# Head norms of a retention and attention trunk: squares in two fp32r parts, head sums in two fp32r passes

## The edit

VectorE copies each unit's squares to an fp32r tile `sq_high` (in the place of `misc`), and writes the difference to `sq_low` (in the place of the squares themselves). TensorE sums the two parts with an fp32r `mean_head`, two matmuls for each half of the tokens. VectorE's order inside a body changes, it waits for `f_saved` ahead of the queries' bodies, and a semaphore `mean_ready` covers the new constant.

```diff
@@ -128,23 +128,24 @@
             [("out_stage", [P, 8, S], F32)],
             [("ada_first", [P, 2 * KT, S], F32)])
         (z_hi, z_lo), (stage, cosT, sinT), (_, wf_hi, wf_lo), (_, q2_first, k2_first), (
-            _, rq_first, rk_first, rv_first) = region(
+            _, rq_first, rk_first, rv_first), (_, sq_low) = region(
             32 * 1024,
             [("z_hi", [P, 4, S], F32R), ("z_lo", [P, 4, S], F32R)],
             [("stage", [P, 6, S], F32), ("cosT", [P, S], F32), ("sinT", [P, S], F32)],
             [("under_stage", [P, 6, S], F32), ("wf_hi", [P, KT, P], F32R), ("wf_lo", [P, KT, P], F32R)],
             [("above_first", [P, 6, S], F32), ("q2_first", [P, S], F32R), ("k2_first", [P, S], F32R)],
             [("above_ret", [P, 4, S], F32), ("rq_first", [P, 2, HALF], F32), ("rk_first", [P, 2, HALF], F32),
-             ("rv_first", [P, 4, RET_DV], F32)])
+             ("rv_first", [P, 4, RET_DV], F32)],
+            [("above_sq", [P, 4, S], F32), ("sq_low", [P, 2, S], F32R)])
         w_raw = sb("w_raw", [P, 2, 2048])
         w_hi = sb("w_hi", [P, 2, 2048], F32R)
         w_lo = sb("w_lo", [P, 2, 2048], F32R)
-        (misc,), (q1_first, k1_first) = region(
-            20 * 1024, [("misc", [P, 5, S], F32)], [("q1_first", [P, S], F32R), ("k1_first", [P, S], F32R)])
+        (misc,), (sq_high,), (q1_first, k1_first) = region(
+            20 * 1024, [("misc", [P, 5, S], F32)], [("sq_high", [P, 2, S], F32R)], [("q1_first", [P, S], F32R), ("k1_first", [P, S], F32R)])
         low_tiles = sb("low_tiles", [P, 2, S])
         ident = sb("ident", [P, P])
         mean_all = sb("mean_all", [P, P])
-        mean_head = sb("mean_head", [P, P])
+        mean_head = sb("mean_head", [P, P], F32R)
         one_col = sb("one_col", [P, 1])
         ident_b = sb("ident_b", [P, P], BF16)
         mask_b = sb("mask_b", [P, P], BF16)
@@ -230,7 +231,7 @@
         gate_k_s, gate_q_s = scratch("gate_k_s", (FOX_HEADS, 6, S)), scratch("gate_q_s", (FOX_HEADS, 4, S))
 
 
-        const_step, const_ready = sem("const_step"), sem("const_ready")
+        const_step, const_ready, mean_ready = sem("const_step"), sem("const_ready"), sem("mean_ready")
         small_loaded, pos_loaded, wf_loaded = sem("small_loaded"), sem("pos_loaded"), sem("wf_loaded")
         stage_dma = [sem(f"stage_dma{i}") for i in range(8)]
         w_loaded = [sem(f"w_loaded{i}") for i in range(2)]
@@ -250,6 +251,7 @@
         angle_ready, trig_done = sem("angle_ready"), sem("trig_done")
         rot_done = sem("rot_done")
         hsq_ready, hsum_full = sem("hsq_ready"), sem("hsum_full")
+        hsq_high_done, hsq_low_done = sem("hsq_high_done"), sem("hsq_low_done")
 
         hvar_ready, hrstd_done = sem("hvar_ready"), sem("hrstd_done")
         hn_done = sem("hn_done")
@@ -380,6 +382,7 @@
             for n in range(2):
                 sp.dma_start(ada_first[:, 4 * n:4 * n + 4, :],
                              in_w(w_ada[0])[:, 4 * n:4 * n + 4, 0:D]).then_inc(ada_first_loaded[n], 16)
+            sp.wait_ge(mean_ready, 1)
             load_pair(0, 0, in_pair(ret_w_in, 0), first=True)
             for n in range(4):
                 sp.dma_start(ada_first[:, 8 + 2 * n:10 + 2 * n, :],
@@ -1028,10 +1031,12 @@
 
             nc.vector.memset(one_col[:], 1.0).then_inc(d_free, 1)
             nc.vector.memset(neg_max[:], 0.0).then_inc(hn_done, 2)
-            chain(nc.vector.memset(mean_head[:], 0.0))
-            nc.vector.memset(mean_head[0:64, 0:64], 1.0 / FOX_DH)
-            nc.vector.memset(mean_head[64:128, 64:128], 1.0 / FOX_DH)
+            plain = w_raw[:, 0, 0:P]
+            chain(nc.vector.memset(plain, 0.0))
+            nc.vector.memset(plain[0:64, 0:64], 1.0 / FOX_DH)
+            nc.vector.memset(plain[64:128, 64:128], 1.0 / FOX_DH)
             chain(nc.vector.memset(mean_all[:], 1.0 / D))
+            nc.vector.tensor_copy(mean_head[:], plain).then_inc(mean_ready, 1)
             dve.wait_ge(vec_ps, 2)
             nc.vector.tensor_copy(bias_a[:], bank[7][:, 0:112]).then_inc(vec_sb, 1)
             nc.vector.tensor_copy(vec[:], bank[7][:, 128:195]).then_inc(vec_sb, 1)
@@ -1298,14 +1303,28 @@
                     dve.wait_ge(qk_hi_done, u + (j + 1))
                     TT(stage[:, j, :], stage[:, j, :], qk_hi[:, j % 2, :].bitcast(F32), ALU.subtract)\
                         .then_inc(qk_lo_done, 1)
+                def split_squares(u, j):
+                    dve.wait_ge(hsq_ready, u + (j + 1))
+                    nc.vector.tensor_copy(sq_high[:, j % 2, :], stage[:, T_SLOT + j % 2, :]).then_inc(hsq_high_done, 1)
+                    dve.wait_ge(hsq_high_done, u + (j + 1))
+                    TT(sq_low[:, j % 2, :], stage[:, T_SLOT + j % 2, :], sq_high[:, j % 2, :].bitcast(F32),
+                       ALU.subtract).then_inc(hsq_low_done, 1)
                 with dve.Fori(0, trips) as i:
+                    u = i * 4 + u_base
                     prep(i * 2 + (w_base + 1), 1)
+                    split_squares(u, 0)
+                    split_squares(u, 1)
                     prep(i * 2 + (w_base + 2), 0)
-                    for j in (0, 2):
-                        apply(i * 4 + u_base, j)
-                        apply(i * 4 + u_base, j + 1)
-                        low(i * 4 + u_base, j)
-                        low(i * 4 + u_base, j + 1)
+                    apply(u, 0)
+                    apply(u, 1)
+                    split_squares(u, 2)
+                    low(u, 0)
+                    low(u, 1)
+                    split_squares(u, 3)
+                    apply(u, 2)
+                    apply(u, 3)
+                    low(u, 2)
+                    low(u, 3)
 
             H16 = FOX_HEADS
             for t in (wf_hi, wf_lo):
@@ -1335,6 +1354,7 @@
             chain(TS(vec[:, QG:QG + 1], vec[:, QG:QG + 1], float(FOX_DH) ** -0.5, None, ALU.mult))
             for j in range(2):
                 dve.wait_ge(stage_dma[T_SLOT + j], T_FQ)
+            dve.wait_ge(f_saved, 160)
             head_norms(2, W_FQ, A_FQ, 8, QG)
 
             def row_max(h, t):
@@ -1792,13 +1812,14 @@
 
             def head_sums(u, j):
 
-                pe.wait_ge(hsq_ready, u + (j + 1))
+                pe.wait_ge(hsq_low_done, u + (j + 1))
                 if j >= 2:
                     pe.wait_ge(hvar_ready, u + (j - 1))
                 for hf in range(2):
-                    cols = slice(hf * HALF, (hf + 1) * HALF)
-                    m = MM(pair[2 + j % 2][:, cols], mean_head[:], stage[:, T_SLOT + j % 2, cols], start=True, stop=True)
+                    MM(pair[2 + j % 2][:, half(hf)], mean_head[:], sq_high[:, j % 2, half(hf)], start=True, stop=False)
+                    m = MM(pair[2 + j % 2][:, half(hf)], mean_head[:], sq_low[:, j % 2, half(hf)], start=False, stop=True)
                 m.then_inc(hsum_full, 1)
+            pe.wait_ge(mean_ready, 1)
             for i in range(2):
                 in_body(i, W_FK, A_FK, lambda j: head_sums(i * 4, j), 2, sums_between(2) if i == 0 else None)
             pe.wait_ge(wf_lo_done, 1)
```

## What the kernel has to compute

```python
def rms_norm(x, gain):
    xf = x.astype(jnp.float32)
    y = xf * lax.rsqrt(jnp.mean(xf * xf, axis=-1, keepdims=True) + EPS)
    return (y * gain.astype(jnp.float32)).astype(x.dtype)

# shared_kv
    k = rms_norm(k.reshape(B, S, FOX_HEADS, FOX_HEAD_DIM), k_norm_gain)
# fox_mixer
    q = rms_norm(q.reshape(B, S, FOX_HEADS, FOX_HEAD_DIM), q_norm_gain)
```

## Baseline

| what | value |
|---|---|
| time, median of three runs | 3185.62 us (3181.11 to 3187.04) |
| the profiled execution's own time | 3181.77 us |
| its span | 3180.2 us |
| TensorE (PE) busy | 3114.9 us, 98% of the span |
| VectorE (DVE) busy | 1307.7 us, 41% |
| ScalarE (ACT) busy | 859.9 us, 27% |
| share of the chain of waits on PE | 90% |
| L1800, head sums: 64 records, one each | 590/592/697 ns (min/median/max) |
| L975, low part of a weight pair on DVE | 2291 ns each |
| L581, gate-row transfers: issue to landing | 2.2/3.0/5.6 us (min/median/max) |
| longest wait of PE for L975, between 1640 and 2100 us | 2.8 us |

### One profiled run, no edit

How to read it: one execution, slowest core, us unless ns; L and a number is a source line. 1 busy time by engine, 2 the same in 40 slices (tenths; PEclk the granted TensorE clock), 3 DMA queues, 4 the chain that set the end, 5 groups by cost and what they waited for, 6 DMA issues and landing times.

```text
span 3180.2 us, 34529 instructions
## 1 busy us (share of the span) xinstructions
PE 3114.9 (98%) x13726; PEld 2489.8 (78%) x13726; DVE 1307.7 (41%) x1541; ACT 859.9 (27%) x1025; POOL 223.3 (7%) x343
## 2 busy tenths in 40 slices
PE   7999999999999999999999999989999999999999
PEld 4788888887777888888887777756767788888887
DVE  6564233255565333333353243145454533333323
ACT  5111222222242111111134344234244211111112
POOL 0000010000010000000010001022121000000000
PEclk9999999999999999999999999999999999999999
DMA  5555565533301111111113224355241111111111
GB/s 221 186 183 201 177 227 194 182 111 101 106 27 40 53 53 41 51 53 40 54 40 105 109 87 156 97 124 116 74 109 50 40 53 53 40 53 53 40 53 54
DMA packets 144636, 302.50 MB, mean 95 GB/s; under 512 B 10225, under 2 KB 72100, under 8 KB 144548
## 3 DMA queue, kind: packets, MB, share of 16 engines
q1 hardware_dynamic: 111188, 185.90, 17.8%
q0 software_dynamic: 33360, 115.38, 11.7%
HBM read 245.93 MB, written 55.18 MB: 95 GB/s over the span
## 4 chain that ended last, share of the span: by engine, by line
PE 90%; DVE 5%; ACT 2%; DMA 2%; issue 1%; POOL 0%; SPq 0%; DVEq 0%; ACTq 0%; POOLq 0%
PE ps L1497 10%; PE ps L1496 10%; PE ps L1493 10%; PE ps L1454 8%; PE ps L1457 8%; PE ps L1460 8%; PE ps L1610 5%; PE ps L1613 5%; PE ps L1616 5%; PE ps L1880 3%; PE ps L1584 3%; PE ps L1588 3%; PE ps L1587 3%; PE ps L1736 1%; PE ps L1708 1%; PE ps L1835 1%
## 5 line engine op out<-in xcount | busy, mean ns | idle before, releaser
L1493 PE MATMUL ps<-z_hi,w_hi 128*128 128x512 f32 x1408 | 552.0, 392 | 0.0
L1497 PE MATMUL ps<-z_hi,w_lo 128*128 128x512 f32 x1408 | 547.9, 389 | 0.0
L1496 PE MATMUL ps<-z_lo,w_hi 128*128 128x512 f32 x1408 | 547.8, 389 | 0.0
L1454 PE MATMUL ps<-h_hi,w_hi 128*128 128x512 f32 x1152 | 452.3, 393 | 3.7 <-DVE w_lo L975 3.6
L1457 PE MATMUL ps<-h_lo,w_hi 128*128 128x512 f32 x1152 | 448.9, 390 | 0.0
L1122 DVE SCALAR_TENSOR_TENSOR xT<-ps,ada,xT 128x512 f32<-128x512 f32 x352 | 258.9, 749 | 443.1 <-PE ps L1497 443.1
L644 ACT ACTIVATE w_hi<-w_raw 128x2048 fp32r<-128x2048 f32 x116 | 221.5, 1909 | 745.3 <-PE ps L1493 487.7
L975 DVE TENSOR_TENSOR w_lo<-w_raw,w_hi 128x2048 fp32r<-128x2048 f32 x116 | 265.7, 2291 | 243.3 <-ACT w_hi L644 243.3
L1460 PE MATMUL ps<-h_hi,w_lo 128*128 128x512 f32 x1152 | 355.1, 389 | 0.0
L1610 PE MATMUL ps<-h_hi,w_hi 128*128 128x512 f32 x768 | 305.3, 398 | 10.4 <-DVE xT L1122 5.5
L1496 PEld LDWEIGHTS ps<-z_lo,w_hi 128*128 128x128 f32 x1408 | 264.3, 188 | 56.7 <-issue 2.2
(11 more groups left out here) (259 smaller groups left out, 3606.6 us busy)
## 6 DMA issues: line engine op xcount, KB each, us to landing
misc<-w_ada SPq DMA_DIRECT2D x80, 512.0 KB, 5.2
w_raw<-w_mlp_in SPq DMA_DIRECT2D x32, 1024.0 KB, 5.5
w_raw<-w_mlp_out SPq DMA_DIRECT2D x32, 1024.0 KB, 5.0
w_raw<-ret_w_in SPq DMA_DIRECT2D x24, 1024.0 KB, 7.9
qk_s<-stage POOLq DMA_DIRECT2D x16, 512.0 KB, 3.6
v_s<-stage POOLq DMA_DIRECT2D x16, 512.0 KB, 4.0
g_s<-stage POOLq DMA_DIRECT2D x16, 512.0 KB, 3.4
misc<-kv_w_ada SPq DMA_DIRECT2D x16, 512.0 KB, 5.3
```

The source lines that it names most:

```text
L1454: m = MM(outs[hf], hi, b_hi[:, k, cols], start=first, stop=False)
L1493: mm = MM(out_bank, hi, z_hi[:, k, half(hf)], start=k == 0, stop=False)
L1496: MM(out_bank, hi, z_lo[:, k, half(hf)], start=False, stop=False)
L1497: mm = MM(out_bank, lo, z_hi[:, k, half(hf)], start=False, stop=k == 3)
```

## A guess before measuring

The prediction took TensorE to bound the kernel. Its terms, -6.5 (saving) + 6 (body ends) + 5 (lower clock) + 8 (gate wait), summed to 12.5 us slower, so 3198 us, with a range of 3190 to 3205 us.

## On the chip

Slower: a run takes 0.51% more time than it did.

The kernel became slower: 3199.12 us (3194.77 to 3202.94, six runs) against 3182.9 us (3178.74 to 3187.04, six runs of the kernel before, measured beside it). The ratio is 1.0051, with a 95% interval of 1.004 to 1.0061, so the change costs 16 us. The profiled execution of the changed kernel has a span of 3201.4 us.

What follows compares the result with a forecast made beforehand.

Steps and rivals of the forecast that it cites:

- The saving: In units 0 and 1 of four bodies, fp32r head sums save about 0.8 us a unit, 6.5 us faster.
- The body ends: Rounding copy and subtraction behind unit 3's squares delay its sums 1.5 us at each of four body ends, 6 us slower.
- The lower clock: After about 3.5 us idle at body ends, TensorE's clock falls: 1.5 us lost each, another 5 us for three or four.
- The gate wait: Before the queries' second low part, VectorE waits for all gate transfers: TensorE 7 us late, plus 1 us for clock.
- The other side: Gate transfers land before VectorE needs them and the clock holds through the short gaps at body ends: about 3185 us.

## Afterwards

### Why the prediction came out where it did

The prediction was 3198 us, 12.5 us slower; measured were 3199.12 us and 16 us. The direction and the parts were right, and one term was clearly too small. That the two times agree within about 1 us is in part luck: the prediction started from 3185.62 us, and the kernel before came out at 3182.9 us when six runs of it were taken.

The main cause is that two new waits of TensorE for VectorE, each worth about 11 us, stand against a saving of 6.5 us. With the wait for the gate-row transfers moved behind the making of the weights' low part, the kernel took 3186.31 us (1.0019 of the kernel before); with the last unit of each body summed in fp32 without VectorE's split it took 3186.83 us (1.0017); with both it took 3175.44 us (0.9979). So neither wait alone explains the 16 us, and without both the idea behind the change is worth 7 us.

- **The saving: right.** It was said that the sums of units 0 and 1 give 0.8 us a unit, 6.5 us in all. The traces show 1.62 us per body, four times, 6.5 us. One fp32 matmul over 512 tokens takes two records with a step of 0.43 us, 0.86 us in all, and an fp32r one 0.226 us. The Trainium skill, "FP8 and Floating Point Precision", under "TensorE Precision Notes", says that true fp32 makes four passes through the array; the trace agrees, with a ratio of 3.8.

- **The body ends: right in the sum, each half a little off.** It was said that a rounding copy of 0.7 us and a subtraction of 1.2 us behind the last unit's squares cost 1.5 us at each of four ends, 6 us, with another 5 us for a lower clock: 11 us. Measured were 0.69 and 1.23 us for the two instructions, 3.29 us of idle TensorE at each end (the kernel before: 0.49 us), and 1.2, 3.8, 3.9 and 2.8 us lost at the four: 11.6 us. The end at which the clock held shows the price of the chain alone, 1.2 us, so the longer chain is 4.8 us of the sum and the clock 6.8 us. The Trainium skill, "VectorE: DVE Perf Modes", under "The perf-mode tier table", has fp32 copies between SBUF tiles at twice the rate of a subtraction of two fp32 tensors; the two rows come near that, 691 against 1226 ns, a ratio of 1.8.

- **The lower clock: right, and shown.** That the idle time brings the clock down was only argued in the prediction, from one row of the kernel before. With the gate wait moved and 13 useless matmuls put into each gap the granted clock was 1.00 at all four ends of the profiled execution and the kernel took 3181.3 us, against 3186.31 us without them. More work made it 5 us faster by the medians, 7 us by the ratios, so about half of the 11.6 us at the ends is the clock. The rest is the longer chain: from there to the kernel with both repairs (3175.44 us) it is another 6 us.

- **The gate wait: the mechanism right, the size too small.** VectorE was to wait for all ten gate-row transfers before it makes the low part that TensorE needs next, and the term for it was "7 us late, plus 1 us for the clock"; it measured 8.2 us late plus 2.7 us for the clock, 10.8 us in all. The last of the ten transfers was taken to need about 3 us, the median of their landings. It was issued at 1896.4 us, and VectorE went on at 1900.50 us: 4.1 us. TensorE was therefore idle for 8.97 us, where it had been idle for 0.80 us before the change. And the granted clock was still 0.50 from 1904 to 1908 us and rose only after, so the first products took 0.43 us a step in place of 0.23 and lost 2.7 us (the lag went from 14.4 us at the first of them to 17.0). The median of one landing was the wrong figure for the last of ten: the longest was 3.8 us in the changed kernel and 5.6 us before. The Trainium skill, "DMA: Bandwidth & Descriptors", under "Anatomy of one DMA", gives a fixed part of about 2 us for a transfer that GpSimd issues, and with the part that goes by size that would be an estimate of 2.2 us for 64 KB; the trace has that only as the shortest of the ten landings.

- **The other side.** The way named for a time of about 3185 us was that the transfers land in time and the clock holds through the short gaps. The transfers did not, and the clock held after one gap of four. These were the two levers: with the first granted by moving the wait and the second by filling the gaps, the kernel took 3181.3 us, level with the kernel before beside it (3182.12 us).

### What to carry to other kernels

A cheaper matmul that needs one more VectorE step on its input pays where other matmuls stand between that step and the sums; here units 0 and 1 gained 6.5 us, and the last unit, with no other matmul to cover its step, lost 11.6 us. When a buffer is put over another one's place, the wait that this needs belongs directly ahead of the first write to it and not at the head of the phase: one line moved was worth 10 us. And count an idle gap of TensorE at its length and, where the matmuls behind it run at the lower clock, once more at what they lose.

### What the hardware showed that was not expected

The same idle time does not always bring the clock down. At the four body ends of the changed kernel TensorE was idle for 3.29 us each time, and the clock held after the first and fell after the other three; with the gate wait moved it held after the third and fell after the first, the second and the fourth. Idle times of 1.3 to 1.4 us, four in each of the two runs with the last unit in fp32, brought it down in none. And a wait of 2.83 us for a weight's low part, ahead of the sums of the first key body, was followed by a lower clock in all six profiles, the kernel before included (a granted clock of 0.63 from 1684 to 1688 us there). So the length of a gap alone does not say what it will cost. The Trainium skill, "TensorE: Matmul & The Clock Gate", under "What's actually happening", says that the point at which the clock rises varies between runs of one kernel. What varies here is the fall after a gap, in one profile of each kernel, so the spread is alike and no run here tests that sentence. A price for such a gap, 1.2 us with the clock held and 2.8 to 3.9 us with it lost, is a mean over several ends and not a number for one.
